# A hybrid decoder layer on eight cores: the second gelu-gate unit moved into the middle of the conv units

## The diff under test

The list of units is changed: MG 1 stands between MA 3 and MA 4. All units, their sizes and their work stay as they were. Since the layout of the weights in HBM and the loads into the ring follow the list, the weights of MG 1 also come after those of MA 3.

```diff
     for i in range(8):
         u.append(("DN1", i, 2816))
-    for i in range(2):
-        u.append(("MG", i, 4096))
+    u.append(("MG", 0, 4096))
     for i in range(8):
+        if i == 4:
+            u.append(("MG", 1, 4096))
         u.append(("MA", i, 4096))
     for i in range(8):
         u.append(("MO", i, 4096))
```

## What the kernel has to compute

```python
# D_MODEL = D_CONV = D_RNN = 1024; w_in is 1024 x 7168
u = h @ p['w_in']
a_b, a_c, a_x, b_x, b_gate, g_a, g_b = jnp.split(u, idx, axis=-1)
conv_a, new_buf_a = _causal_dwconv(a_c * a_x, buf_a, p['conv_a_w'])       # width 3
y_a = (a_b * conv_a) @ p['w_out_a']
conv_b, new_buf_b = _causal_dwconv(b_x, buf_b, p['conv_b_w'])             # width 4
conv_b = conv_b + p['conv_b_b']
rg, h_last = _rglru(conv_b, h0, ...)                                      # h = a_t * h + u_t
y_b = (jax.nn.gelu(b_gate, approximate=True) * rg) @ p['w_out_b']
merged = jax.nn.sigmoid(g_a) * y_a + jax.nn.sigmoid(g_b) * y_b
return merged @ p['w_o'], new_buf_a, new_buf_b, h_last
```

## Baseline

| | |
|---|---|
| time, median of 3 runs (lowest to highest) | 1597.39 us (1596.82 to 1597.46) |
| time of the profiled execution, and its span | 1598.55 us, 1597.0 us |
| spans of the eight cores | 1587.4 to 1597.0 us |
| TensorE (PE) busy | 1548.9 us, 97% |
| VectorE (DVE) busy | 768.6 us, 48% |
| ScalarE (ACT) busy | 710.0 us, 44% |
| chain that ended last | PE 89%, DMA 5%, DVE 2%, issue 2%, ACT 2% |
| ACT table loads | 80, 102.6 us |

### One profiled run, no edit

The page is one execution under the profiler, slowest core; times in us unless marked ns, Lnnn a source line. Parts: engine busy times, 40 slices in busy tenths (PEclk is TensorE's granted clock), DMA queues, the critical chain, the costliest instruction groups (busy, mean ns, idle before and its releaser), DMA issues.

```text
span 1597.0 us, 29505 instructions; the slowest of 8 cores (1587.4 to 1597.0 us)
## 1 busy us (share of the span) xinstructions
PE 1548.9 (97%) x10406; PEld 1014.3 (64%) x10406; DVE 768.6 (48%) x1515; ACT 710.0 (44%) x1342; POOL 127.9 (8%) x245
## 2 busy tenths in 40 slices
PE   6999999999999999999999999999999999999996
PEld 3666666666666666666566666666666656666664
DVE  3223488646321732349874632272135888564114
ACT  3223578436322432357854632341236766363222
POOL 2000000001001100000000100110000000010000
PEclk9999999999999999999999999999999999999998
DMA  9995925749367985593555945697658375694541
GB/s 179 180 146 84 155 54 106 129 85 167 71 111 116 194 181 106 91 170 59 106 107 93 166 73 88 119 190 139 121 91 141 63 123 106 107 154 69 100 73 72
DMA packets 39022, 187.07 MB, mean 117 GB/s; under 512 B 4320, under 2 KB 4448, under 8 KB 31200
## 3 DMA queue, kind: packets, MB, share of 16 engines
q0 software_dynamic: 34704, 167.26, 62.1%
q1 hardware_dynamic: 4176, 17.93, 3.5%
HBM read 343.48 MB, written 8.95 MB: 221 GB/s over the span
## 4 chain that ended last, share of the span: by engine, by line
PE 89%; DMA 5%; DVE 2%; issue 2%; ACT 2%; SPq 0%; ACTq 0%; DVEq 0%; POOLq 0%
PE P L565 89%; DMA wring<-wall 3%; DMA xs<-xin 2%; DVE big L614 1%; ACT L606 1%; ACT sqf L606 0%; DVE hy L614 0%; ACT sgb L606 0%; ACT rstd L606 0%; ACT hy L606 0%; DVE rstd L614 0%; DVE sgb L628 0%; DVE cbb L623 0%; ACT big L606 0%; SPq L664 0%
## 5 line engine op out<-in xcount | busy, mean ns | idle before, releaser
L565 PE MATMUL P<-hy,wring 128*128 128x346 bf16 (+3 forms) x7296 | 1113.1, 311 | 11.0 <-DMA wring<-wall 9.6
L565 PEld LDWEIGHTS P<-hy,wring 128*128 128x128 bf16 x7296 | 713.6, 98 | 375.3 <-issue 14.4
L565 PE MATMUL P<-big,wring 128*128 128x346 bf16 (+1 forms) x2880 | 450.2, 311 | 9.0 <-DVE CARH L633 4.4
L565 PEld LDWEIGHTS P<-big,wring 128*128 128x128 bf16 x2880 | 279.3, 97 | 158.1 <-issue 11.6
L606 ACT ACTIVATE sgb<-P 128x346 f32<-128x346 f32 (+1 forms) x360 | 162.7, 460 | 411.0 <-PE P L565 381.8
L614 DVE TENSOR_TENSOR big<-P,sgb 128x346 bf16<-128x346 f32 (+1 forms) x264 | 135.4, 518 | 365.4 <-PE P L565 339.2
L695 POOL DMA_DIRECT2D wring<-wall x240 | 127.2, 536 | 1409.6 <-PE P L565 1391.0
L606 ACT ACTIVATE hy<-P,dpar 128x346 f32<-128x346 f32 (+1 forms) x144 | 79.1, 550 | 259.4 <-PE P L565 259.2
L614 DVE TENSOR_TENSOR rstd<-rstd,sqf 128x346 f32<-128x346 f32 (+1 forms) x108 | 56.1, 520 | 236.0 <-ACT sqf L606 231.6
L606 ACT ACT_TABLE_LOAD x80 | 102.6, 1283 | 32.1 <-PE P L565 26.4
L623 DVE SCALAR_TENSOR_TENSOR cbb<-P,par_sb,cbb 128x346 f32<-128x346 f32 (+2 forms) x144 | 81.9, 570 | 24.4 <-ACT cbb L606 22.6
(11 more groups left out here) (59 smaller groups left out, 574.4 us busy)
## 6 DMA issues: line engine op xcount, KB each, us to landing
wring<-wall POOLq DMA_DIRECT2D x132, 512.0 KB, 11.1
wring<-wall POOLq DMA_DIRECT2D x60, 1024.0 KB, 10.8
wring<-wall POOLq DMA_DIRECT2D x48, 704.0 KB, 7.7
xs<-xin SPq DMA_DIRECT2D x8, 692.0 KB, 10.8
yout<-big SPq DMA_DIRECT2D x8, 692.0 KB, 7.0
yout<-big SPq DMA_DIRECT2D x4, 696.0 KB, 16.6
xs<-xin SPq DMA_DIRECT2D x4, 348.0 KB, 6.2
xs<-xin SPq DMA_DIRECT2D x2, 696.0 KB, 10.4
```

Source lines behind the costliest of these rows:

```text
L565: ins = e.matmul(out, lhs_list[k], rhs_list[k], start=(start and k == 0), stop=(stop and k == nk - 1))
```

## Measured

The edit saved 0.53% of the run time.

| | before | after |
|---|---|---|
| median, lowest to highest | 1597.43 us, 1596.82 to 1600.26 | 1588.99 us, 1588.62 to 1591.48 |
| ratio, 95% interval | | 0.9947, 0.9934 to 0.9959 |
| profiled execution: time, span of the slowest core | 1598.55, 1597.0 us | 1591.48, 1589.9 us |
| mean span of the eight cores in it | 1592.3 us | 1582.0 us |

The kernel became faster by 8.4 us. The forecast was 1593 us, in a range of 1586 to 1600. Some executions on this chip take longer, with a lower clock on half of its cores; all ratios here leave them out.

What follows compares the result with a forecast made beforehand. TensorE was taken to bound the kernel nearly everywhere, with VectorE close in the mixer. Minus 6.6, minus 2, plus about 2 us and something lost to the reshuffled schedule made about minus 5: 1593 us, range 1586 to 1600.

Steps and rivals of the forecast that it cites:

- The wait for the copy behind the scans goes: Mixer: VectorE's backlog at the end of the conv units shrinks, and with it TensorE's 4.4 us in two waits.
- VectorE begins its conv work one unit earlier: Mixer: with MG between fourth and fifth conv unit, VectorE starts earlier and its backlog shrinks; no separate size.
- TensorE has a filler while the first group of scans drains: Mixer, between fourth and fifth conv unit: the MG unit gives TensorE work while scans drain; no separate size.
- minus 6.6 us for the waits: Mixer: TensorE's 4.4 us for the copy behind the scans and most of 2.2 us for sgb go.
- minus 2 for the clock: Late mixer stretches: a third to a half of the 4.9 us of clock loss behind the waits goes.
- plus about 2 for table switches: ScalarE: gelu wanted twice per stream; six more loads, 7.7 us, mostly hidden, an estimated 1 to 2 us on the path.
- the reshuffled schedule: Whole schedule: something lost to the new order, no own size, in a sum of about minus 5 us.
- The 2.2 us for sgb: Mixer: TensorE's wait for sgb, of which most was to go with VectorE's backlog.
- The two terms against: Costs: more table switches on ScalarE, about 2 us, and something unsized lost to the reshuffled schedule.
- The waits for weights: TensorE's 10.6 us of waits stay, since the ring has the same sizes in the same order of places.
- The way to the other side: Lane 0's conv units meet lane 1's norm on VectorE; PE stalls 2 to 3 us per pair: 1602 us; slower 0.23.

Runs made afterwards that it cites:

- second reshuffle: The kernel before with the list scheduler's accepted lateness on TensorE (PE_EPS) at 0.20 in place of 0.15 us, nothing moved; ratio 1.0019 to before.

## Review

### Why the prediction was right

**The main cause.** A unit is a block of weights with all work that uses it, and each core works on two streams of tokens at a time, lane 0 and, some units behind it, lane 1. Moving the second gelu-gate unit between the fourth and fifth conv unit took 0.53% off (1597.43 to 1588.99 us, ratio 0.9947, 0.9934 to 0.9959), because TensorE no longer stands still behind VectorE in the mixer. Per core, waits of TensorE in the three mixer passes that VectorE ended fell from 5.9 us to none; those that ScalarE ended stayed (4.9 and 4.6 us). All waits there that were not for DMA fell from 10.7 to 4.7 us, and the clock loss, nearly all of it behind such waits, from 4.3 us to none. That makes 10.3 us, as much as the mean span of the eight cores lost; the slowest core, which sets the time, lost 8.4 us. That VectorE's load is behind these waits was shown by taking some of it away: with two of three taps of a convolution left out, the kernel before was already at 0.9941 of its time, its waits in the first two passes fell from 4.9 to 0.3 us, and the change was worth 0.15% in place of 0.53%.

**"The wait for the copy behind the scans goes": right in full.** It was 4.4 us on every core before and is nothing on every core after.

**"VectorE begins its conv work one unit earlier": right, and the lead reaches the wait.** The first conv tap on VectorE comes 4.0, 3.9 and 3.1 us behind the first gelu of a pass, where it came 7.3, 7.1 and 7.1 us behind. In the second pass the copy keeps this lead: it starts 81.9 us behind the first gelu, where it started at 85.4 us. That an earlier copy can be enough shows with the two taps left out and the unit at its old place: the copy started at 81.5 us, and no wait for it was left. But an early start need not reach the copy: with lane 0 alone moved, VectorE started early too, the copy came at 85.0 us, and the kernel was 0.42% slower with 6.3 us of waits for the copy (core 2).

**"TensorE has a filler while the first group of scans drains": seen, but in another place, and not shown to be needed.** The wait stood at the second group of scans, where lane 0 turns to its output units. What TensorE runs there now is lane 1's second gate unit: four gelus from 780.69 to 783.90 us in the second pass, and the output units go on at 785.98 us, 0.02 us behind the start of the copy. With lane 1 alone moved the wait for the copy was gone as well, but TensorE idled 2.4 us for a gelu some 45 us ahead of it, and the time was 0.28% above before (its weights were also loaded a second time). With the unit after the sixth conv unit, lane 1's gelus came too late (at 294.80 us, where TensorE stopped until 278.31 us) and the copy as late as before (85.5 us): 5.4 us of the wait were there, and the kernel was 0.51% slower. Of the five arrangements measured with the scheduler's constants as they were, only both lanes moved to this place gave a gain. Whether the earlier copy alone would have given it was not separated from the filler, since moving the unit does both.

**The sizes.** The forecast was minus 6.6 us for the waits, minus 2 for the clock, plus about 2 for table switches, and the rest up to minus 5 for the reshuffled schedule. Per core the waits gave minus 6.0 us. The 2.2 us for sgb, a result of ScalarE, were counted as nearly won and stayed (2.5 us); waits for other results went in their stead (VectorE's in the last pass among them). The clock loss was put at a third to a half of 4.9 us, and all of it went, a mean of 4.3 us per core; 1.8 of the 4.9 us stood behind a wait for weights, a kind that the prediction itself held to stay. The two terms against do not show: there are two more table loads (80 to 82), not six, 2.6 us of ScalarE's time, and the waits that ScalarE ended did not grow. So the clock was put too low and the costs too high, and the forecast of 1593 us stands 4 us above the time measured. The Trainium skill, in "ScalarE: Activation LUTs", section "What ACT_TABLE_LOAD costs", puts a load at about 1283 ns and a drain beside it at about 1380 ns. The trace agrees with the first (mean 1283 ns) and shows no room for the second: an activation ends at 779.38 us, the load starts at 779.39 and the next activation at 780.69 us. The waits for weights were forecast to stay; they fell from 10.6 to 8.3 us on the slowest cores of the two profiles, and scatter from core to core.

**The way to the other side was real, one place further on.** The prediction named as its risk that lane 0's conv units meet lane 1's norm on VectorE and TensorE stalls 2 to 3 us per pair. It did not come with this change, but with the unit after the first conv unit: there TensorE waited 8.5 us for lane 1's normed input, 5.6 us at one time, and the kernel was 0.96% slower.

**What was luck, and what stays open.** The fine order from the list scheduler can be worth more than the change: one constant of it altered, with nothing moved, made the kernel before 1.39% slower, some 22 us and more than the whole range of the forecast, and another constant made it 0.19% slower. The prediction had no term for an effect of that size, so that the time fell into the range was in part luck. The changed kernel was 1.1% faster than the unchanged one in the one other order in which both were measured, had no wait for the copy in either order (the unchanged one had none in its second reshuffle, and other waits in its place), and no reshuffle of before found the gain; but in that order it was 0.25% slower than the unchanged kernel in its own. Nearly half of the waits won (2.9 of 6.0 us) lie in the last pass, where no experiment singled out their cause. How large the gain would be over many orders, and why the neighbouring places and the single lanes bring just those other waits, was not settled.

### What to carry to other kernels

Look for units that load the bottleneck engine and hardly its follower, and do not run all of them in front: placed later, they let the follower start early and leave the bottleneck engine work for the moment when the follower's chain (here scans and their products) must end before the next matmul can start. Judge the place by when that chain ends, not by when it starts: here early starts that did not end earlier gained nothing. When two lanes share one list, a unit has two times of execution: ask for each lane what it covers there. And price a wait of two or three us of TensorE with the slower matmuls behind it, here 4.3 us of clock on 10.7 us of waits and 3.1 us more for weights; before trusting a gain of half a per cent from a moved unit in a scheduled program, measure it in a second order.

### What the runs showed that was not expected

The wait for the copy, which the order of instructions sets, was 4.4 us on all eight cores of the kernel before, while those for weights go from 2.0 to 10.4 us between the cores of one execution of the changed kernel. So its spans lie between 1577.2 and 1589.9 us, a wider spread than the change itself is worth.
